# Reordering the opening stage of a hybrid decoder step: one table load, the square roots, and the gain and shift of the input norm

## The edit

Four things move:

- the load of `onehot` (`bucket_rows`) goes from the head of SyncE's queue to GpSimd's, behind the two loads of the bias table, and counts on their semaphore;
- the square roots of group 0 go behind the second of the four copies of strips on ScalarE;
- those of groups 1 and 2, which stood behind six of eight chunks of the group before, go ahead of all chunks of it;
- gain and shift of group 1 go ahead of VectorE's four copies of the third group (`xT by vec`).

```diff
 @block.sync
-        e.dma_start(onehot[0:33, :], I["bucket_rows"]).then_inc(*E.moved("bucket_in"))
         for t in range(NT):
             e.dma_start(X1[:rows(t), t, :], xp[t * P:(t + 1) * P] if t < 8 else xs).then_inc(*E.moved(f"x{t}_in"))
...
 @block.tensor
         e.wait_ge(*E.at("tab_in"))
-        e.wait_ge(*E.at("bucket_in"))
...
 @block.scalar
         def turned(g, rings=("vec", "act")):
             a, n = GROUPS[g][0] * P, sum(rows(t) for t in GROUPS[g])
             for c in range(NC):
-                if c == 6 and g < 2:
-                    roots(g + 1)
                 ring = "act" if c % 2 else "vec"
...
-        roots(0)
         for a in range(0, STRIPW, 512):
             n = min(512, STRIPW - a)
             e.wait_ge(*E.full("act"))
             bk = E.job("act")
             act(strip_tmp[0:H, a:a + n], bk[0:H, 0:n], ACT.Identity, scale=-1.0).then_inc(*E.drained("act", "strip rows"))
+            if a == 512:
+                roots(0)
         e.wait_ge(*E.at("lncol_in"))
+        roots(1)
         turned(0)
+        roots(2)
         turned(1)
...
 @block.vector
         gain_and_shift(0)
+        gain_and_shift(1)
         a, n = GROUPS[2][0] * P, sum(rows(t) for t in GROUPS[2])
         E.jobs["vec"] = 7
         e.wait_ge(*E.at("lncol_in"))
...
             ts(xT[:, c, a:a + n], bk[:, 0:n], lncol[:, 0, c:c + 1], lncol[:, 1, c:c + 1], ALU.mult, ALU.add).then_inc(*E.drained("vec", "xT by vec"))
-        gain_and_shift(1)
         gain_and_shift(2)
...
 @block.gpsimd
         e.dma_start(tab33[0:32, :], I["rel_bias_table"]).then_inc(*E.moved("tab_in"))
         e.dma_start(tab33[32:33, :], I["masked_row"]).then_inc(*E.moved("tab_in"))
+        e.dma_start(onehot[0:33, :], I["bucket_rows"]).then_inc(*E.moved("tab_in"))
```

## What the kernel has to compute

```python
xp = layer_norm(x_prompt, ln_in_g, ln_in_b)      # 1024 tokens x 1024
xs = layer_norm(x_sample, ln_in_g, ln_in_b)      # 32 tokens x 1024
...
p = jnp.einsum('btd,dp->btp', h, w_in) + b_in    # project(h): the combined input projection
...
s = s + rel_bias(table, dist)                    # the bias strips: table rows picked by bucket of distance
...
xp = layer_norm(ALPHA * xp + mixer(xp), ln1_g, ln1_b)
xp = layer_norm(ALPHA * xp + moe_block(xp, ...), ln2_g, ln2_b)
```

## Baseline

| | us |
|---|---|
| median of 3 runs | 1355.54 |
| lowest, highest | 1354.18, 1358.18 |
| the profiled execution | 1354.18 |
| its span in the trace | 1352.3 |
| PE (TensorE matmul) busy | 1230.2 (91%) |
| DVE (VectorE) busy | 757.9 (56%) |
| ACT (ScalarE) busy | 411.6 (30%) |
| POOL (GpSimd) busy | 169.1 (13%) |
| PE's share of the chain that ended last | 74% |

### Its profile

One profiled execution on the slowest core, in us unless ns is written; L12 is line 12 of the kernel. 1 busy time (PEld: TensorE's weight loads), 2 busy tenths in 40 slices (PEclk: granted clock), 3 DMA queues, 4 the chain that ended last, 5 costly groups with the idle time before them and its releaser, 6 DMA issues.

```text
span 1352.3 us, 19490 instructions
## 1 busy us (share of the span) xinstructions
PE 1230.2 (91%) x6850; PEld 743.8 (55%) x6850; DVE 757.9 (56%) x1772; ACT 411.6 (30%) x872; POOL 169.1 (13%) x177
## 2 busy tenths in 40 slices
PE   6999999999999999889898999999839999999880
PEld 4687777877876545656566664445324333333320
DVE  6844765755654102577778773434764433334766
ACT  4331422322322101346576771313201111111331
POOL 0121031220211000110000000000001111112323
PEclk8999999999999999989999999999958999999995
DMA  9840120130201303124110006400267977576974
GB/s 296 268 117 1 33 63 2 32 63 19 78 1 48 108 6 63 69 58 127 43 42 1 17 17 196 135 32 16 85 223 256 322 269 257 209 266 228 325 287 148
DMA packets 126245, 163.19 MB, mean 121 GB/s; under 512 B 31617, under 2 KB 100529, under 8 KB 126166
## 3 DMA queue, kind: packets, MB, share of 16 engines
q1 hardware_dynamic: 111014, 108.56, 26.3%
q0 software_dynamic: 15152, 53.60, 10.9%
HBM read 225.02 MB, written 36.45 MB: 193 GB/s over the span
## 4 chain that ended last, share of the span: by engine, by line
PE 74%; DVE 14%; DMA 5%; issue 3%; ACT 2%; POOL 1%; DVEq 0%; POOLq 0%; ACTq 0%
PE act L701 16%; PE vec L1256 10%; PE vec L1009 9%; PE vec L730 7%; PE vec L759 4%; PE act L934 4%; PE vec L922 3%; PE vec L1269 2%; PE act L1269 2%; DMA arena<-x_rows,arena 2%; PE act L946 2%; DMA out_y_prompt<-arena 2%; PE act L959 1%; DVE arena L1963 1%; PE vec L711 1%
## 5 line engine op out<-in xcount | busy, mean ns | idle before, releaser
L701 PE MATMUL act<-arena 128*128 128x352 f32 x768 | 238.6, 466 | 0.0
L701 PEld LDWEIGHTS act<-arena 128*128 128x128 f32 x768 | 145.2, 193 | 76.0 <-issue 3.1
L1256 PE MATMUL vec<-arena 128*64 128x512 f32 x768 | 174.3, 606 | 4.1 <-DMA arena<-in_exp_w 3.0
L1009 PE MATMUL vec<-arena 128*128 128x512 f32 (+1 forms) x288 | 128.2, 600 | 0.8 <-DVE arena L1988 0.8
L1256 PEld LDWEIGHTS vec<-arena 128*64 128x64 f32 x768 | 54.5, 139 | 107.1 <-issue 106.8
L730 PE MATMUL vec<-arena 128*128 128x512 f32 (+1 forms) x256 | 100.3, 546 | 0.0
L1009 PEld LDWEIGHTS vec<-arena 128*128 128x128 f32 (+1 forms) x288 | 51.5, 182 | 69.2 <-issue 67.3
L1502 ACT ACTIVATE arena<-arena 128x640 f32<-128x640 f32 (+15 forms) x128 | 81.3, 639 | 9.0 <-DVE arena L1963 8.9
L1963 DVE CUSTOM_DVE_ANT_0 arena<-vec,arena 128x128 f32<-128x128 f32 (+6 forms) x168 | 68.8, 430 | 24.6 <-PE vec L922 15.6
L2295 DVE TENSOR_SCALAR arena<-arena 128x256 f32<-128x256 f32 x24 | 7.1, 296 | 132.6 <-ACT arena L1593 132.5
L1493 ACT COPY arena<-act 128x512 f32<-128x512 f32 (+11 forms) x176 | 63.1, 428 | 54.4 <-PE act L934 54.1
(11 more groups left out here) (427 smaller groups left out, 1887.0 us busy)
## 6 DMA issues: line engine op xcount, KB each, us to landing
arena<-in_exp_w SPq DMA_DIRECT2D x144, 1024.0 KB
y_rows<-arena POOLq DMA_DIRECT2D x24, 512.0 KB, 6.6
arena<-in_w_in SPq DMA_DIRECT2D x16, 512.0 KB, 6.7
arena<-in_x_prompt SPq DMA_DIRECT2D x8, 512.0 KB, 5.9
x_spill<-arena POOLq DMA_DIRECT2D x8, 512.0 KB, 4.0
arena<-x_spill SPq DMA_DIRECT2D x8, 512.0 KB, 5.2
arena<-in_cache_fox_kv SPq DMA_DIRECT2D x16, 256.0 KB, 3.3
x_rows<-arena POOLq DMA_DIRECT2D x8, 512.0 KB, 2.9
```

The costliest lines, as they stand in the source:

```text
L701: last = mm(bk[:, 0:n], W[k % 2][:, c, m * P:(m + 1) * P], xT[:, c, a:a + n], start=c == 0, stop=c == NC - 1)
L1009: last = mm(bk[:r], src, Wo[half][:, c, :], start=c == 0, stop=c == NC - 1)
L1256: last = mm(gu_bank[p][o], xgT[p][:, c, o], Wgu[:, slot, c, :], start=c == 0, stop=c == NC - 1)
```

## Forecast, written ahead of the run

The prediction took TensorE to set the end of the opening stage, its third piece waiting for VectorE's copies: 6.3 us late plus 2.7 for half clock, less 0.8 given back, +8.2 us: 1363.7 us, between 1359.8 and 1367.5.

## Timing with the edit

Change in run time: +0.6%.

| | before | after |
|---|---|---|
| median of 20 runs, us | 1353.84 | 1362.23 |
| lowest, highest, us | 1347.72, 1358.97 | 1354.03, 1367.06 |
| profiled execution, us | 1354.18 | 1358.54 |
| its span, us | 1352.3 | 1356.7 |

The change made the kernel slower: ratio 1.006, 95% interval 1.0046 to 1.0075, which is 6.2 to 10.2 us on 1353.84. Single executions of one kernel lie up to 13 us apart, so the two spans (4.4 us apart) are one draw each; the place where the time went is read from the opening stage.

A forecast was written before the change was run, and what follows sets the result against it.

The forecast's parts named there:

- The landing of the norm's bias row: Opening stage, VectorE: the row's landing at 30.86 us, at most 0.4 us earlier, sets the start; third piece 6.3 us late.
- What the moved load and roots do ahead of that: TensorE before the third piece: first strips 1 to 2 us later, the 3.32 us wait changed; only its idle time changes.
- TensorE idles there some 5 us: Ahead of the third projection piece: TensorE waits about 5 us for VectorE's copies.
- The piece then runs at half clock, 2.7 us: Projection after the idle stretch: granted clock 0.50 for some 5.4 us, which loses 2.7 us.
- Later waits on VectorE give back 0.8 us: After the opening stage: VectorE's own chain starts only about 4 us later, so later waits may return some 0.8 us.

## Looking back

### Why the prediction was right, and where its steps were off

The forecast was slower by 8.2 us, at 1363.7 us; measured were 1362.23 us, a ratio of 1.006 (1.0046 to 1.0075), or some 8.1 us. The main cause is the one it named. **Gain and shift of the second group, put ahead of VectorE's four copies of the third group, make those copies end at 47.5 instead of 40.1 us, and TensorE's third projection piece (the third group's tokens), which needs them, starts at 47.64 instead of 40.86 us: 6.8 us, which the next stage still has in full** (81.02 against 74.16 us). That move alone made the kernel slower, by a ratio of 1.0078 (1.0049 to 1.0107); the load and the roots without it gave 1.0015 (0.9997 to 1.0033).

- *The landing of the norm's bias row sets when VectorE starts its gain and shift, and the third piece comes 6.3 us late.* Right in kind, 0.5 us short. The forecast gave the row up to 0.4 us for the load taken off the queue's head; it landed at 31.13 instead of 30.86 us, 0.3 us later, and the piece began 0.1 us after the copies had ended. The parts add up: 7.19 us of moved work, 0.27 for the row and 0.10 for the start, less 0.78 us by which the copies had been done early, are 6.78.
- *What the moved load and roots do ahead of that (the front: strips of relative bias, transposes, the first two pieces) only changes how long TensorE idles before the third piece.* Right for the start of the piece. With the front as before, TensorE waited 7.89 us and started the piece at 47.46 us; with the whole change it waited 2.71 us and started at 47.64 us. What the load and the roots cost (2.1 us at the third piece when they stand without the gain and shift) is not added to the wait but hidden in it. But how long it idles matters for the clock, as the next two steps show.
- *TensorE idles there some 5 us.* Off: 2.71 and 2.92 us in two traces. The forecast had the front 1 to 2 us late from the strips; it was 4.1 us late. It missed the other end of the moved roots: ScalarE stood ready for the square roots of the third group, whose variances came at 27.65 us, with the copies of the second group queued behind, and TensorE's first piece needed a bank that these copies free. That wait (2.56 us) came with a first piece at half clock for a part, 6.67 us.
- *The piece then runs at half clock, 2.7 us.* This step failed for the change as a whole: after 2.7 to 2.9 us idle the granted clock stayed at 1.00 in both traces, and the piece took 4.96 us. The mechanism is real where the wait is long: with gain and shift moved alone, after 7.89 us idle, the clock was 0.64 over a piece of 7.64 us; with the wait filled with extra matmuls it was 1.00 and 2.5 us came back. So in these traces the slower front went with a shorter wait and spared the third piece the half clock, and the price of half clock was paid in the first piece, where the later wait hid it. The times agree (1.006 for the whole change, 1.0078 for the move alone), but their intervals overlap.
- *Later waits on VectorE give back 0.8 us.* Not seen: the level products of head 0 started 6.85 us late, and the delay was 6.85 us again at 240 us, behind one stretch of lowered clock in either trace that had moved it to 8.49 and back.

So the steps that the traces show add up to 6.8 us, and that the sum came out nearer to the measured 8.1 is luck: the wait was 0.5 us dearer than forecast, the give-back did not come, and the clock term, which the traces do not show at this place, had been added. The time itself stood on 1355.54 us for the kernel before, from three runs, where 20 gave 1353.84. The remaining 1.3 us are no more than the scatter of the runs (the interval begins at 6.2 us), and the records of all executions speak for 6.8. Each has its mean granted clock: over 42 executions of the kernel before and 37 of the kernel after, a line of time against that clock, with one slope for both, puts the kernel after 6.8 us higher at the same clock (an estimate, standard error 0.3 us). At a mean clock of 0.954, for one, six executions before took 1353.5 us on the mean and eight after 1360.7. The means of all of them lie 7.6 us apart; the other 0.8 us goes with a mean clock of 0.9526 after against 0.9533 before, a difference as small as its scatter. That is a fit and no experiment. Whether the third piece does run at half clock in some executions of the whole change was not caught in a trace and stays open.

### What to carry to other kernels

Moving work ahead of something that another engine waits for costs by the slack of that consumer: here 0.8 us of slack stood against 7.2 us of moved work. When two changes delay the same consumer by different ways, take the later of the two and not their sum, and measure each alone: the load and the roots without the gain and shift put the third piece 2.1 us later, and beside the wait they added nothing to its start. A wait on TensorE can have a second price, a lowered clock behind it (7.64 instead of 4.99 us for the piece after 7.89 us idle, 4.96 us after 2.71), and how late TensorE arrives decides how long it waits. A lowered clock costs nothing where a later event sets the next start: the first piece at half clock, 1.7 us longer, left the start of the third piece where it was.

### What the runs showed of the hardware

TensorE's clock after idleness: it had fallen to 0.50 by the end of an idle 3.32 us in the trace of before. Within 7.89 us it fell too (0.70 on the mean of that stretch), and the next piece took 7.64 us, 2.7 us more than the 4.99 of the same piece with the wait filled. It stayed at 1.00 through 2.71 and 2.92 us ahead of the third piece in the two traces of the whole change. But in the same two traces it fell behind a wait of 2.56 and 2.57 us, and only after the matmuls had resumed, in the first piece (mean 0.74 over 29.15 to 35.81 us and over 28.69 to 35.20 us). Ahead of the second transposes shorter waits had a lowered clock behind them as well: 2.30 us with the gain and shift moved alone (0.55 over 22 to 24 us), 2.32 us with the load and the roots alone (0.50 over 24 to 26 us); 1.61 us with the whole change did not (1.00 over 24 to 26 us). So the length of a wait does not order these results, waits of nearly the same length gave both, and one trace can't price them.

Extra matmuls into a bank that is about to be overwritten held the clock at 1.00 through the wait and gave 2.5 us back; the next piece started at 47.61 against 47.46 us, in both just behind VectorE's copies. The Trainium skill, "TensorE: Matmul & The Clock Gate", section "Why this matters for your kernels", advises against long idle gaps between bursts of matmuls because the clock falls back in them. The 7.89 us wait without and with the extra matmuls (0.64 against 1.00 over the next piece) agrees. Some of the shorter waits above had a lowered clock behind them too, and there the measurement decides.
